# Half of the first gate's modulation as VectorE dot products over transposed weight tiles

## The edit

The blocks of modulation columns 0 to 1023 of `g_m` (8 tiles, `MOD_K0` entries 4 * 8 and 4 * 9) leave the modulation list. The remaining ten blocks behind them move forward by four steps, so that modulation ends with step 31 instead of 35. The 1024 columns come as eight transposed tiles ("dot", 128 columns each) instead, placed in `PLAN` behind the projection tiles of steps 29 to 34. DVE works each one off in two parts (`gate_part`): the first multiplies two quarters (512 elements) with each of the two conditions, four instructions; the second does the other half (1024 elements), two instructions. The 16 parts go to positions x = 3 * s + phase from 89 to 104, that is one after each gap's DVE work from the end of step 29 to the end of step 34; the part of phase 0 stands between `lo` and `gap(s, 0)`. A dot tile keeps its ring buffer until its second part is done (`gm_ok`). In step 36 `gate_columns` adds three partial sums and the bias.

The broadcast of `silu(cond)` for this goes into four buffers `sbm` of 128 x 1024 floats, loaded by POOL with four DMAs ahead of `kvA`; three of them lie where the column blocks 8 and 9 of U are written later, so `u_out` of block 8 waits for all dots. `kvD` moves to another place (where gate weights of the RG-LRU lay) and its load to the fourth RG-LRU round.

```diff
-MOD_K0 = [16, 0, 18, 2] + [4 * j for j in [5, 1, 6, 2, 7, 3] + list(range(8, 20))]
+MOD_K0 = [16, 0, 18, 2] + [4 * j for j in [5, 1, 6, 2, 7, 3] + list(range(10, 20))]
+DOTS = 8
+DOT_SLOTS = {c + 3 * 30 - 1: c for c in range(2 * DOTS)}
+def dot_tiles(s):
+    return [DOT_SLOTS[x] // 2 for x in range(3 * s, 3 * s + 3) if x in DOT_SLOTS and DOT_SLOTS[x] % 2 == 0]
...
-        plan += [("mod", m, kg) for kg in kgs] + [step_key(s)]
+        plan += [("mod", m, kg) for kg in kgs] + [step_key(s)] + [("dot", j, 0) for j in dot_tiles(s)]
...
+    for x, c in DOT_SLOTS.items():
+        freed[TILE["dot", c // 2, 0]] = TILE[step_key(x // 3 + 1)] + 0.5
...
-    kvD = at("kvD", [P, 2, 256], U0 + 55296)
+    kvD = at("kvD", [P, 2, 256], U0 + 64512)
...
+    sbm = [[at(f"sbm{c}{b}", [P, D // 2], off) for b, off in enumerate(offs)]
+           for c, offs in enumerate(((U0 + 49152, U0 + 53248), (U0 + 57344, X0 + 16384)))]
+    dot_out = at("dot_out", [P, NC], X0 + 20480)
+    dot_sum = at("dot_sum", [P, DOTS, 2, 3], U0 + 66560)
...
+                    elif PLAN[last][0] == "dot":
+                        sp.wait_ge(gm_ok, 6 * PLAN[last][1] + 6)
...
+                        if n == IN_N - 2 and tb == 0:
+                            act.wait_ge(gm_ok, 6 * DOTS)
...
+            def gate_part(x):
+                if x not in DOT_SLOTS:
+                    return
+                j, second = DOT_SLOTS[x] // 2, DOT_SLOTS[x] % 2
+                t = TILE[("dot", j, 0)]
+                w = raw_of(t).rearrange("p k n -> p (k n)")
+                lo_, hi_ = slice(0, D // 2), slice(D // 2, D)
+                if second:
+                    dve.wait_ge(gm_ok, 6 * j + 4)
+                    for c, dst in ((0, w[:, lo_]), (1, w[:, hi_])):
+                        V.scalar_tensor_tensor(dst, w[:, hi_], 1.0, sbm[c][1][:, :], ALU.mult, ALU.mult,
+                                               accum_out=dot_sum[:, j, c, 2:3]).then_inc(gm_ok, 1)
+                    return
+                if j == 0:
+                    dve.wait_ge(sbm_in, 64)
+                dve.wait_ge(raw_in[SLOT[t]], 16 * USE[t])
+                for b in range(2):
+                    q = slice(NC * b, NC * b + NC)
+                    if b or j:
+                        dve.wait_ge(gm_ok, 6 * j + 2 * b)
+                    for c, dst in ((0, dot_out[:, :]), (1, w[:, q])):
+                        V.scalar_tensor_tensor(dst, w[:, q], 1.0, sbm[c][0][:, q], ALU.mult, ALU.mult,
+                                               accum_out=dot_sum[:, j, c, b:b + 1]).then_inc(gm_ok, 1)
+
+            def gate_columns():
+                dve.wait_ge(gm_ok, 6 * DOTS)
+                m = modc[:, G_M:G_M + DOTS, :]
+                link(V.tensor_reduce(m, dot_sum[:, :, :, :], AX_X, ALU.add))
+                link(V.tensor_tensor(m, m, pc1[:, 32 + G_M:32 + G_M + DOTS].unsqueeze(2).to_broadcast([P, DOTS, 2]), ALU.add))
...
                     lo(*step_key(s + 1))
+                gate_part(3 * s)
...
                     if KG - 1 in kgs:
                         mod_out(m)
+                gate_part(3 * s + 1)
...
                     gap(s, 1)
+                gate_part(3 * s + 2)
+                if s == IN_STEPS - KG:
+                    gate_columns()
...
-            pool.dma_start(kvD[:, :, :], cgqa.rearrange("b a j p h d -> p (b a j) (h d)")).then_inc(kvd_in, 16)
...
+                if n == 3:
+                    pool.wait_ge(l_gate, 12)
+                    pool.dma_start(kvD[:, :, :], cgqa.rearrange("b a j p h d -> p (b a j) (h d)")).then_inc(kvd_in, 16)
...
             pool.wait_ge(l_y, 4)
+            pool.wait_ge(srow_w, 16)
+            for c in range(2):
+                for b in range(2):
+                    pool.dma_start(sbm[c][b][:, :], bass.AP(tensor=silu_d.tensor, offset=D * c + D // 2 * b,
+                                                            ap=[[0, P], [1, D // 2]])).then_inc(sbm_in, 16)
             pool.dma_start(kvA[:, :, :], cdiff.rearrange("b a j p h d -> p (b a j) (h d)")).then_inc(kva_in, 16)
...
+        elif kind == "dot":
+            out[t] = w_mod[:, P * (G_M + a):P * (G_M + a + 1)].T
```

More of the change, by code:

```diff
@@ L115 @@
         MOD_NO[_t] = len(MOD_NO)
-    elif _key[0] != "gate":
+    elif _key[0] not in ("gate", "dot"):
         GEMM_NO[_t] = len(GEMM_NO)
@@ L338, in build @@
         srow_t, srow_ok, srow_w, sbc_in, dot_ok = (sem(n) for n in ("srow_t", "srow_ok", "srow_w", "sbc_in", "dot_ok"))
+        sbm_in, gm_ok = sem("sbm_in"), sem("gm_ok")
         stored = sem("stored")
```

## The computation

```
mod = silu(cond) @ w_mod + b_mod                   # w_mod is 2048 x 12288
sh_m, sc_m, g_m, sh_f, sc_f, g_f = split(mod, 6)   # six vectors of 2048
h = rmsnorm(x, g0) * (1 + sc_m) + sh_m
m = mixer(h @ w_in)                  # differential attention, RG-LRU, neighbourhood attention, GQA
x = x + g_m * rmsnorm(m @ w_out, g1)
h = rmsnorm(x, g2) * (1 + sc_f) + sh_f
a, g = split(h @ w_ffn_in, 2)
x = x + g_f * rmsnorm((silu(g) * a) @ w_ffn_out, g3)
```

## Where the time went without the edit

| | |
|---|---|
| median of 3 runs | 1799.8 us (1799.41 to 1800.14) |
| the profiled execution's own time | 1798.27 us |
| span in its profile | 1796.4 us |
| PE busy | 1763.2 us, 98% of the span |
| DVE busy | 947.0 us, 53% |
| ACT busy | 659.8 us, 37% |
| POOL busy | 125.9 us, 7% |
| share of PE in the chain of work that ended last | 93% |
| granted PE clock, mean | 0.999 of full speed |
| steps 28 to 35 in the trace | 343.3 to 446.4 us |

### One profiled run, no edit

How to read it: one execution, slowest core, us unless ns; L and a number is a source line. 1 busy time by engine, 2 the same in 40 slices (tenths; PEclk the granted TensorE clock), 3 DMA queues, 4 the chain that set the end, 5 groups by cost and what they waited for, 6 DMA issues and landing times.

```text
span 1796.4 us, 22651 instructions
## 1 busy us (share of the span) xinstructions
PE 1763.2 (98%) x9499; PEld 1526.4 (85%) x9499; DVE 947.0 (53%) x1276; ACT 659.8 (37%) x952; POOL 125.9 (7%) x172
## 2 busy tenths in 40 slices
PE   5999999999999999999999999999999999999998
PEld 4667666677778879999999999999999988888886
DVE  5554578633657677356656633333333455555554
ACT  3422354443464344222222222222222344454542
POOL 1001045420300010000000000000000000000000
PEclk9999999999999999999999999999999999999999
DMA  9988777775322242345454443433333333333331
GB/s 395 349 331 318 299 270 273 294 265 228 114 104 94 104 177 117 118 172 203 167 207 188 182 147 117 140 118 124 135 117 140 119 124 134 117 138 121 121 113 71
DMA packets 47046, 317.37 MB, mean 177 GB/s; under 512 B 5433, under 2 KB 7665, under 8 KB 10017
## 3 DMA queue, kind: packets, MB, share of 16 engines
q1 hardware_dynamic: 44592, 305.35, 45.4%
q0 software_dynamic: 2288, 10.56, 1.8%
q10 hardware_dynamic: 64, 0.02, 0.0%
HBM read 310.52 MB, written 5.39 MB: 176 GB/s over the span
## 4 chain that ended last, share of the span: by engine, by line
PE 93%; DVE 3%; DMA 2%; ACT 1%; issue 0%; POOL 0%; SPq 0%; DVEq 0%; POOLq 0%; ACTq 0%
PE ps L1158 41%; PE ps L934 7%; PE ps L936 7%; PE ps L935 7%; PE ps L828 7%; PE ps L829 7%; PE ps L827 7%; PE ps L806 3%; DMA raw<-in_weights 2%; PE ps L1048 1%; PE ps L1071 1%; DVE wlo L1224 1%; PE ps L1106 1%; PE ps L894 1%; PE ps L896 1%; PE ps L895 1%
## 5 line engine op out<-in xcount | busy, mean ns | idle before, releaser
L1224 DVE TENSOR_TENSOR wlo<-raw,whi 128x1024 fp32r<-128x1024 f32 x376 | 459.8, 1236 | 692.6 <-ACT whi L460 692.1
L460 ACT ACTIVATE whi<-raw 128x1024 fp32r<-128x1024 f32 x376 | 392.3, 1058 | 829.7 <-PE ps L1158 507.0
L1158 PE MATMUL ps<-h_hi,whi 128*128 128x384 f32 x1408 | 471.4, 335 | 0.5 <-DVE h_lo L1303 0.5
L1158 PE MATMUL ps<-h_hi,wlo 128*128 128x384 f32 x1408 | 470.4, 334 | 0.0
L1158 PE MATMUL ps<-h_lo,whi 128*128 128x384 f32 x1408 | 470.3, 334 | 0.0
L1158 PEld LDWEIGHTS ps<-h_hi,whi 128*128 128x128 f32 x1408 | 264.3, 188 | 0.7 <-issue 0.7
L1158 PEld LDWEIGHTS ps<-h_lo,whi 128*128 128x128 f32 x1408 | 264.3, 188 | 0.0
L1158 PEld LDWEIGHTS ps<-h_hi,wlo 128*128 128x128 f32 x1408 | 264.3, 188 | 0.0
L934 PE MATMUL ps<-whi,h_hi 128*128 128x512 f32 x624 | 259.8, 416 | 0.2 <-DVE wlo L1224 0.2
L936 PE MATMUL ps<-wlo,h_hi 128*128 128x512 f32 x624 | 244.5, 392 | 0.0
L935 PE MATMUL ps<-whi,h_lo 128*128 128x512 f32 x624 | 243.6, 390 | 0.0
(11 more groups left out here) (257 smaller groups left out, 1363.6 us busy)
## 6 DMA issues: line engine op xcount, KB each, us to landing
raw<-in_weights SPq DMA_DIRECT2D x278, 1024.0 KB, 4.9
raw_x<-in_weights SPq DMA_DIRECT2D x6, 1024.0 KB, 18.5
xT<-in_x_t SPq DMA_DIRECT2D x4, 768.0 KB, 7.0
out<-x_sb SPq DMA_DIRECT2D x6, 512.0 KB, 2.7
x_sb<-in_x_sample POOLq DMA_DIRECT2D x1, 2048.0 KB, 11.0
sbc<-silu_rows POOLq DMA_DIRECT2D x1, 2048.0 KB, 8.2
gw<-in_lru_gate_w SPq DMA_DIRECT2D x4, 256.0 KB, 3.3
out<-U POOLq DMA_DIRECT2D x4, 256.0 KB, 5.6
```

Source lines behind the costliest of these rows:

```text
L460: nc.scalar.activation(whi[:, 2 * (g % RING) + b], raw_of(t)[:, HK * b:HK * b + HK].rearrange("p k n -> p (k n)"), ACT.Copy).then_inc(w_hi, 1)
L1158: return nc.tensor.matmul(ps[bank][:, 0:T], w[:, k % KH * P:(k % KH + 1) * P], xs[:, k, :], start=first, stop=last)
L1224: V.tensor_tensor(wlo[:, 2 * SLOT[t] + b], raw_of(t)[:, HK * b:HK * b + HK].rearrange("p k n -> p (k n)"), whi[:, 2 * (g % RING) + b].bitc ...
```

## On the chip

New time over old: 1.0144, so slower.

The changed kernel takes 1826.0 us in the median of 4 runs (1824.1 to 1826.9) against 1800.0 us of the kernel before (1799.4 to 1800.2): ratio 1.0144, 95% interval 1.0126 to 1.0161, so 1.4% slower. Its profiled execution took 1826.05 us with a span of 1824.2, 27.8 us above that of before.

The account below looks back on a forecast made before the run. PE, busy 98% of the span, was taken as the bound: 20.7 us of stalls less 8.3 spared plus 2 for the clock, 14.4 on 1798.27, and 1.5 for the median, gave 1814.2 us; range 1805 to 1827.

Parts of the forecast that it names:

- What PE is spared: Modulation on PE: eight tiles and two block turns go, saving 8.3 us.
- What the dots cost DVE: Dot parts on DVE: 2.6 us per first part, 2.4 per second, 40 us for eight tiles.
- Where PE is made to wait: Steps 29 to 35: late loads and dot parts ahead of evictions stall PE, 20.7 us lost in sum.
- P0: Step 29: PE stalls 2.2 us because the tile of step 30 lands later, delaying `lo`, row maximum and exponentials.
- V1: Step 30: PE stalls 6.1 us for `evict`, behind a later-issued load, `lo` and a dot part.
- P3: Step 31: PE stalls 2.4 us for ACT, which does `hi` and a copy after a late load.
- V7: Step 33: PE stalls 2.9 us for `evict` 6, behind `lo` and two dot parts.
- V8: Step 34: no wait predicted, 0 us; the weights of step 35 were to land in time, at 438.4.
- The clock: PE's clock may fall behind the stall in step 30: 2 us taken, bounds 0 and 6.
- the third rival: DVE or the clock becomes the bound, through several clock falls or longer first parts: 1818 to 1830, chance 0.22.
- the likeliest case: The dots behave as described, with stalls in steps 29 to 35: 1807 to 1818, chance 0.57.
- DVE hides it all: faster: Rival: the dots fit into DVE's idle time, only PE's 8.3 us count: 1791.5, chance 0.07.

Follow-up runs that it names:

- e5t_spread_tiny: Changed kernel with load list and dot slots laid out anew, three of four broadcast loads early, each dot cut to 8 elements; 1791.3 us.
- e3_sbm_early: Changed kernel with three of the four `sbm` broadcast loads moved to the first three RG-LRU rounds; 1822.6 us.
- e1_tiny_dots: Changed kernel with its list, loads and waits kept, but each dot instruction shrunk to 8 elements; 1822.0 us.
- e2_dots_alone: Kernel before, all modulation kept on PE, plus 48 unused multiplications of the dots' sizes on DVE in the change's slots; 1806.8 us.
- the new list: Changed kernel's load list with one modulation tile per step in 28 to 35, dot tiles behind the next step's projection tile; alone 1803.8 us.
- e7_spread_ahead: Changed kernel with the new list and new dot slots, most broadcast loads early, slot 0 parts of steps 33 to 35 ahead of `lo`; 1792.8 us.

## Review

### Why the prediction was right, and where its sum was short

**What PE is spared** was right: 8.3 predicted, 8.4 from `e5t_spread_tiny`.

**What the dots cost DVE** was right: four parts of 512 that start at 417.00 let the next eviction start at 419.58 (2.6 predicted, 2.6 measured), the two of 1024 take 2.29 (2.4 predicted; the row at 387.38 of the chain above), no longer than `lo`'s pair of the same size. The halved rate that the Trainium skill states in "Vector Engine (DVE) Microarchitecture Reference", section "Points that are easy to get wrong", does not show in 2.29 us for twice 1024 elements.

**Where PE is made to wait** was right in mechanism; that the sum came near, 20.7 predicted and 23.8 measured, is partly luck. The waits one by one, from the timeline of PE (in brackets the wait and what ended it):

```profile
372.24 0.48 PE L1080 MATMUL ps<-par,pb 128*128 128x128 f32 x1 [5.60 <-ACT pb L620]
390.08 0.77 PE L1090 MATMUL ps<-kvD,pT 128*128 128x128 f32 x2 [6.35 <-DVE U L1489]
409.95 0.30 PE L1080 MATMUL ps<-par,pb 128*128 128x128 f32 x1 [3.50 <-ACT kT L609]
415.18 0.80 PE L1090 MATMUL ps<-U,pT 128*128 128x128 f32 x2 [2.17 <-ACT pT L609]
437.64 0.49 PE L1090 MATMUL ps<-U,pT 128*128 128x128 f32 x2 [2.70 <-ACT pT L609]
444.26 0.46 PE L1090 MATMUL ps<-kvD,pT 128*128 128x128 f32 x2 [0.82 <-DVE U L1489]
454.54 0.49 PE L1090 MATMUL ps<-kvD,pT 128*128 128x128 f32 x2 [2.99 <-ACT pT L609]
```

| wait | predicted | measured |
|---|---|---|
| P0, step 29 | 2.2 | 5.6 |
| V1, step 30 | 6.1 | 6.35 |
| P3, step 31 | 2.4 | 3.5 |
| V3, step 31 | 2.7 | 2.2 |
| V6, step 33 | 2.4 | 2.7 |
| V7, step 33 | 2.9 | 0.8 |
| V8, step 34 | 0 | 3.0 |

P0 was too small mainly because the load took 11.0 us where 8.2 was taken; `e3_sbm_early` shows 3 us of that to be the rows' traffic. (The prediction's "ceiling" of 431 GB/s is not one: the earlier trace rows have a slice of 466.) V8 was missed: the tile of step 35, predicted to land in time, is issued behind that of dot 7 at 443.85, takes 8.2 us and reaches ACT's `hi` only at 452.11, while PE wants V8 at 451.6. V7 was too large by 2.1, and a PE that waits less at V7 wants V8 sooner. The small waits predicted in steps 32, 34 and 35, 2.4 us together, did not come. So 3.4 us too little at P0, 3.0 at V8 and 1.1 at P3 stand against 2.1 too much at V7 and these 2.4; smaller differences make up the rest.

**The clock** is the term that failed. "Bounds 0 and 6; I take 2, one block slow for most of its length" measured 10.4 us in steps 29 to 35, and up to 12.4 with what lies behind step 35. The prediction let one of the stalls lower the clock; behind P0, V1, V3, V6 and V8 alike it is lower: 0.67 from 372.24 to 380, 0.66 from 390.08 to 396.64, and 0.71 to 0.73 in the last section's windows. What the third rival said, "If the clock falls at several stalls (2 to 6 us more)", with a chance of 0.22, is what happened, and for more than those 6 us: 1826 lies in its 1818 to 1830, not in the 1807 to 1818 of the likeliest case. Of the profiled execution's 27.8 us over before, the sum had 14.4; it lacks 3.1 us of waits, 8.4 of clock in these steps, and the 2.0 behind step 35, where the prediction expected equal times. The stated range, 1805 to 1827, held the result by only 1 us. The Trainium skill's "TensorE: Matmul & The Clock Gate", section "Why this matters for your kernels", warns that the clock falls in idle gaps between bursts of matmuls; the trace agrees, with 0.76 in step 30, though not for every gap (0.98 behind P3).

**DVE or the list.** The prediction put load chain and dot parts into one sum. The runs part them: the list without DVE's work costs 22.7 us over before with the 8.3 spared already taken off (`e1_tiny_dots`), DVE's work without the list, and with nothing spared, 7.5 (`e2_dots_alone`). In the new list there is no such loss, and the dots cost about 1.5 us (`e7_spread_ahead` against `e5t_spread_tiny`). Among the rivals "DVE hides it all: faster" was wrong for this list; that the same dots can nearly be hidden is shown by 1792.8 us.

What stays open: how the 22 us of the new list divide between two tiles fewer up to step 32 and the buffers that it hands to the projection tiles; no run parts these two.

### What to carry to other kernels

In a list of loads over a ring of buffers, work that replaces other work must be given back the same lead: count the tiles between two critical loads and look which buffer each load inherits, and when that is freed, since an in-order queue stops at the first that isn't. Price every idle gap on PE twice, once for the wait and once for the slow stretch behind it; here the second was nearly half of the first. Idle time of an engine is usable where it waits for something that comes late anyway (ahead of `lo`), not between a late arrival and the work that others wait for.

### What the runs showed of the hardware

- The length of one wait does not tell whether the clock falls behind it. In windows that begin at P3, V3, V6, V7 and V8 of the change, behind waits of 3.5, 2.2, 2.7, 0.8 and 3.0 us, the clock is lower behind the second, third and fifth, and not behind the first, which is the longest:

```profile
409.95:415.18 5.23, 3.06 (x14) 2.21 (x14) 5.13 (x16) 1.24 (x5) 0.00 (x0) 0.98 0.18 60
415.18:420.93 5.75, 5.75 (x21) 4.59 (x22) 5.30 (x16) 1.73 (x4) 0.00 (x0) 0.72 1.00 416
437.64:443.45 5.81, 5.80 (x19) 4.24 (x19) 5.78 (x14) 0.49 (x1) 0.00 (x0) 0.71 0.00 0
444.26:451.50 7.24, 7.24 (x38) 5.91 (x38) 3.36 (x12) 1.16 (x3) 0.00 (x0) 1.00 1.00 380
454.54:460.90 6.36, 6.36 (x26) 4.93 (x27) 6.29 (x16) 0.94 (x3) 0.00 (x0) 0.73 0.00 0
```

- Filling the gaps with matmuls on unrelated data kept the clock at 1.00, at 0.23 us for each filler of 128 by 128.
- With POOL at work beside it, `lo`'s pair took 3.11 us in step 29 of the change, 3.35 in `e7_spread_ahead` and 2.92 in the kernel before, against 2.36 at its usual rate; one of POOL's multiplications beside it took 1.71 us (at 368.52) instead of 0.73. That each slows the other is read from these times; no run takes POOL's work away.
